# Order of a scan's tree, a low part and the gate products in a decoder block on eight cores

### Which function is being tuned?

```python
h = rmsnorm(x, norm_mix)
proj = h @ w_in            # q, keys and values of three branches, NSA gates, u (SSM input), ga, gb
# attention: compressed, selected and sliding window branches, softmax each, gated sum -> y_a
# S5: a diagonal complex scan over the sequence
def step(carry, u_c):
    bu = einsum('cbgh,gph->cbgp', u_c, B_bar)
    a_cum, x_loc = lax.associative_scan(op, (a_chunk, bu), axis=0)
    xs = x_loc + a_cum * carry[None]
    return xs[-1], real(einsum('ghp,cbgp->cbgh', Cm, xs))
y = gelu(ys + d_skip * u);  y_b = y * sigmoid(y @ w_glu)
merged = sigmoid(ga) * (y_a @ w_proj_a) + sigmoid(gb) * (y_b @ w_proj_b)
x = x + merged @ w_out
gate, val = split(causal_dwconv(rmsnorm(x, norm_ffn) @ w_up))   # width 3
x = x + (silu(gate) * val) @ w_down                             # d_ff 2816
return rmsnorm(x, norm_final)
```

### What was edited?

Four edits. The products of ones at the start go from 30 to 38. The tenth unit's low part, `lo(9)`, is made ahead of `stack(1)` and not behind it. On VectorE the tree levels 0 and 1 stay behind the second score; levels 2 and 3 now both stand behind the third score and 4 and 5 behind the fourth (before: one level behind each of the third to the sixth), and `first_block` stands behind the fifth score (before: the seventh). On TensorE the sixteen gate units are spread otherwise over the twelve steps. No arithmetic is changed.

```diff
-WARM = 30
+WARM = 38

-GATES_IN = [[0, 1], [2], [3], [4], [5], [6, 7], [8], [9, 10], [11], [12], [13, 14], [15]]
+GATES_IN = [[0, 1], [2], [3, 4], [5, 6], [7], [8], [9], [10, 11], [12], [13], [14], [15]]

             lo(8)
+            lo(9)
             stack(1)
-            lo(9)
             transition()

                 scaled(s)
-                if s < LEVELS:
-                    tree(s)
-                if s == LEVELS:
+                if s < 4:
+                    tree(2 * s - 2)
+                    tree(2 * s - 1)
+                if s == 4:
                     first_block()
```

### What does the profiler show before the change?

How to read it: one execution, slowest core, us unless ns; L and a number is a source line. 1 busy time by engine, 2 the same in 40 slices (tenths; PEclk the granted TensorE clock), 3 DMA queues, 4 the chain that set the end, 5 groups by cost and what they waited for, 6 DMA issues and landing times.

```text
span 292.1 us, 10264 instructions; the slowest of 8 cores (282.8 to 292.1 us)
## 1 busy us (share of the span) xinstructions
PE 247.4 (85%) x4537; PEld 215.4 (74%) x4537; DVE 157.9 (54%) x413; ACT 91.5 (31%) x202; POOL 65.1 (22%) x119
## 2 busy tenths in 40 slices
PE   8779999969969897999997586878787687978992
PEld 8658788859969776767686555877777687977991
DVE  0589998998595469875420100314856545740005
ACT  2897376492221974231332062001100000010000
POOL 0049010408997000000999400000000000000000
PEclk9999999988997999999999669999999888868886
DMA  6999989966198897979978958989979988988001
GB/s 139 299 356 254 297 264 310 230 183 217 47 299 242 270 314 254 320 237 309 293 223 288 321 219 328 305 273 284 302 240 289 291 270 291 288 258 281 7 2 36
DMA packets 21919, 72.52 MB, mean 248 GB/s; under 512 B 2587, under 2 KB 5147, under 8 KB 21875
## 3 DMA queue, kind: packets, MB, share of 16 engines
q1 hardware_dynamic: 21587, 71.85, 78.4%
q10 hardware_dynamic: 288, 0.03, 0.1%
HBM read 70.54 MB, written 1.33 MB: 246 GB/s over the span
## 4 chain that ended last, share of the span: by engine, by line
PE 55%; DVE 15%; issue 10%; POOL 8%; ACT 7%; DMA 3%; SPq 0%; POOLq 0%; DVEq 0%
PE bank L1050 19%; PE bank L1077 8%; PE bank L780 7%; POOL xo L151 4%; POOL tmpg L154 3%; DMA x<-in_xT 3%; PE bank L811 3%; PE bank L958 3%; DVE sm L163 3%; DVE wl L1105 3%; PE bank L966 2%; PE bank L974 2%; PE bank L752 2%; PE bank L753 2%; DVE hl L1112 1%
## 5 line engine op out<-in xcount | busy, mean ns | idle before, releaser
L1050 PE MATMUL bank<-h,w 128*64 128x66 f32 x1408 | 47.7, 232 | 13.7 <-issue 13.0
L1050 PEld LDWEIGHTS bank<-h,w 128*64 128x64 f32 x1408 | 45.8, 146 | 15.5 <-issue 14.7
L752 PE MATMUL bank<-hh,wh 128*128 128x512 f32 x64 | 25.7, 402 | 3.4 <-DVE wl L1105 3.1
L1077 PE MATMUL bank<-gg,w 128*64 128x64 f32 x704 | 25.2, 247 | 1.4 <-issue 1.4
L1077 PEld LDWEIGHTS bank<-gg,w 128*64 128x64 f32 x704 | 25.0, 162 | 1.5 <-issue 1.5
L780 PEld LDWEIGHTS bank<-hn,w 128*64 128x64 f32 x640 | 20.3, 137 | 7.5 <-issue 7.1
L754 PE MATMUL bank<-hh,wl 128*128 128x512 f32 x64 | 24.9, 390 | 0.0
L753 PE MATMUL bank<-hl,wh 128*128 128x512 f32 x64 | 24.9, 390 | 0.0
L780 PE MATMUL bank<-hn,w 128*64 128x66 f32 x640 | 22.2, 223 | 0.0
L743 ACT ACTIVATE sl<-cv 128x128 f32<-128x128 f32 x11 | 3.4, 310 | 53.9 <-DVE cv L1491 53.9
L154 POOL TENSOR_TENSOR tmpg<-xo,mul 128x128 f32<-128x128 f32 x24 | 9.1, 408 | 45.9 <-DVE xo L1379 45.3
(11 more groups left out here) (243 smaller groups left out, 470.6 us busy)
## 6 DMA issues: line engine op xcount, KB each, us to landing
w<-in_wst SPq DMA_DIRECT2D x122, 512.0 KB, 5.6
x<-in_xT SPq DMA_DIRECT2D x4, 512.0 KB, 10.1
uo<-uo_scr SPq DMA_DIRECT2D x8, 156.0 KB, 3.9
pre<-in_pre SPq DMA_DIRECT2D x1, 1010.0 KB, 9.7
u_scr<-uraw SPq DMA_DIRECT2D x1, 880.0 KB, 7.6
uc<-u_scr SPq DMA_DIRECT2D x1, 880.0 KB, 9.6
mask<-in_mask SPq DMA_DIRECT2D x1, 528.0 KB
cst<-in_cst SPq DMA_DIRECT2D x1, 327.5 KB, 12.4
```

Source lines behind the costliest of these rows:

```text
L752: M.matmul(out, s_hi, m_hi, start=first, stop=False)
L1050: ins = M.matmul(out[cols, 0:NQ], w[:, k, cols], x_[:, NQ * k:NQ * k + NQ], start=(k == 0), stop=(k == KT - 1), skip_group_check=True)
L1077: ins = M.matmul(quarter(DN_BANK + o // 4, o % 4)[cols, 0:OWN], w[:, o, cols], gg[:, k], start=(k == 0 and o % 4 == 0), stop=(k == UPC - 1 ...
```

### How long did it take before?

| | |
|---|---|
| Time, median of 2 runs | 292.45 us (291.82 to 293.07) |
| Profiled execution | 293.86 us; span of the slowest core 292.1 us |
| Spans of the eight cores | 282.8 to 292.1 us |
| Mean granted TensorE clock by core | 0.913 to 0.932 |
| TensorE busy | 247.4 us (85%) |
| VectorE, ScalarE, GpSimd busy | 157.9, 91.5, 65.1 us |
| Granted clock of core 0, 186 to 200 us, 228 to 258, 258 to 285 | 1.00, 0.81, 0.77 |
| Share of the chain that ended last | PE 55%, DVE 15%, issue 10%, POOL 8% |
| Moved by DMA | 72.5 MB, 248 GB/s over the span |

### What was predicted before the run?

TensorE, busy 85% of the span, was taken as the bound, through its waits and its clock. 3.3 + 5.0 + 3.0 - 1.5 = 9.8 us takes 292.45 to about 282.6 us, range 279.5 to 287.5.

### Faster or slower?

The edit saved 4.0% of the run time.

The change makes the kernel faster: ratio of the times after to the times before 0.9602, 95% interval 0.9526 to 0.9678. The medians are 284.13 us (11 runs) and 295.0 us (10 runs of the kernel before). The ratio leaves out disturbed executions, among them the profiled one of the kernel after, which took 285.16 us, so it is not the quotient of the medians; the five that it uses took 279.78 to 283.36 us.

A forecast was written before the change was run, and what follows sets the result against it.

The forecast's parts named there:

- The wait for GpSimd: Before the outputs: TensorE's 5.01 us wait for the end of GpSimd's eight blocks vanishes, a gain of 5.0 us.
- The clock behind that wait: Behind the GpSimd wait: clock granted at 0.50 for 9 us; without the idle time about 3 us more saved.
- The tenth unit's low part: Before V0 and V1: TensorE's 2.26 us wait goes, plus 1 to 1.5 us of lowered clock; put at 3.3 us.
- The eight products more at the start: Start: they take 1.9 to 2.5 us, at most 1 us late, absorbed by the next waits; put at 0.
- That no turn would wait for VectorE's denser steps: Scores: their waits stay covered, since maxima and exponentials arrive before the turns; no loss put for it.
- What is given back late: Beside the weight stream: TensorE runs further ahead, short gaps of 1 to 2 us recur; one more costs 1.5 us.
- The strongest way to slower: Last 60 us: lowered clock 0.8 begins at 186, costing 8 us; with other losses the kernel ends at 295 us.
- The three gains: Low part of the tenth unit 3.3 us, GpSimd wait 5.0 us, clock behind that wait 3.0 us.

### Why was the prediction right, and which steps of it missed?

Forecast were 282.6 us, a range of 279.5 to 287.5, and faster by over 2% at 0.85. Measured were 284.13 us (median) and a ratio of 0.960, which makes 280.8 us of the 292.45. The main cause of the gain is that TensorE no longer sits idle for 5.0 us until GpSimd has carried the scan through its eight blocks, and so no longer works at half clock for the 9 us behind that wait. Moving the tree and the first block alone takes 8.6 us from the stretch between the first turn and the merge products (46.2 us for 54.8, medians of the cores); with the new spread of the gates it takes the same 46.2 us.

1. **The wait for GpSimd was put at 5.0 us.** It measured 5.1: from the first turn to the outputs 45.9 us before, 40.8 after. With two levels of the tree behind each score, GpSimd starts its blocks about 7 us earlier against the turns, as forecast, and is done 2 us before it is needed, so a still earlier start would bring nothing.

2. **The clock behind that wait was put at 3.0 us.** It measured 3.6 (5.4 us for 9.0 from the outputs to the merge products; 3.1 on the mean, as two of the eight cores had the low clock for a shorter time). The granted clock there was 0.50, the lower of the two levels, 1.2 GHz of 2.4, after 5.0 us without a product. With the wait kept but filled with 22 products of ones, the clock stayed at 1.00 and the stretch took 5.4 us, so the cause is the idle time and not the place in the kernel. The Trainium skill, "TensorE: Matmul & The Clock Gate", Part 1, has the same two levels and gives half rate as the state behind idle time; the trace agrees (0.50).

3. **The tenth unit's low part was put at 3.3 us.** The wait for it, 2.2 to 2.3 us on six cores and 1.5 us on two, is gone on all of them, and with the lowered clock that four of the eight cores had behind it (0.85 to 0.93 in the 10 us around the wait on them, 1.00 now on all eight), the first query product came 3.2 us earlier, 3.0 with this part alone. In the time this part alone brought 0.7%, some 2.1 us (ratio 0.9929, 0.9873 to 0.9985); the interval does not exclude the whole 3.3 us. The one trace of it loses 1.7 us again behind the merge products (mean of the cores).

4. **The eight products more at the start were put at 0.** With 30 in place of 38 the first query product started 0.2 us later; the ratio to the kernel before was 0.968 (0.958 to 0.979), and 0.960 (0.953 to 0.968) with 38. No effect can be told from the noise.

5. **That no turn would wait for VectorE's denser steps** held, and more clearly than I expected when I tried the tree alone: the spread of the gates is not needed for it.

6. **What is given back late was put at 1.5 us, one more gap. This term was mis-sized.** The down-projection went from 27.4 to 31.3 us between the medians of its ends, 3.9 us longer; core by core it grew by 2.8 us on the mean. Its gaps without a named releaser sum to 1.1 us on the mean of the eight cores before and 4.7 us after, on core 0 three in place of one. They come every 128 product records, and only while weights stream in. TensorE reaches this stage 11.4 us earlier, the last weights are issued only 3.4 us earlier (medians of the cores), so more of the stage lies beside the stream. With the down-projection's loads cut to an eighth the gaps vanished and the stage took 25.5 us; that kernel ran in 273.9 us, 0.933 of the kernel before on the same chip. So part of the gain turned into gaps beside the stream. In them TensorE lacks its own instructions: of 660 such gaps over 0.3 us in the eight kernels traced, 654 end 1.20 to 1.65 us after a packet of 16,384 bytes on the queue that the profile calls "instruction", and one such packet comes for every 259 of TensorE's records. What in the stream holds these packets back is open. The Trainium skill, "Runtime: NRT & Kernel Launch", Instruction fetch mechanics, says that instructions come in blocks of 16 KiB, 256 instructions, and that crossing into the next is mostly hidden. The size and the period agree; "mostly hidden" does not for the up- and down-projection beside the stream, where most crossings show a gap, of up to 4.2 us, and agrees where the stream is over.

7. **The strongest way to slower**, a lowered clock of the last stages that begins earlier, did not come. From 228 to 258 us all eight cores had a granted clock of 0.77 to 0.81 before; after, cores 0, 1, 6 and 7 had 0.79 to 0.83 and cores 2 to 5 had 0.93 to 1.00. When this clock falls varies, over the cores and kernels traced from 164 us to not at all. Cores 0 and 1, 2 and 3, 4 and 5, 6 and 7 take it within 0.3 us of each other, or neither does, in all eight kernels traced. The Trainium skill, "TensorE: Matmul & The Clock Gate", Part 1, names a third level, 13/16 of full clock, that a die takes once three of its cores run dense products. The level agrees with the 0.81 of these stretches. That the whole die takes it does not: after the change cores 0 and 1 took it and cores 2 and 3 did not, nor did 4 and 5 beside 6 and 7, and the measurement decides. What sets it off no run here shows.

The terms as measured, 5.1 + 3.6 + 3.2 - 3.9, give 8.0 us, and with 0.9 us lost ahead of the turns and 0.5 us gained between the merge products and the down-projection 7.6 us, which is what the medians of the cores show (last product at 274.9 for 282.5). The three gains came out close to their forecast (11.9 for 11.3 us); the loss was over twice as large as forecast. The slowest core went from 292.1 to 283.4 us, 8.7 us. The ratio over many executions shows more, 4.0%, or 11.7 us of 295.0. The difference lies in the execution that was profiled: it took 285.16 us, 3 us more than the median of the five from which the ratio is made (282.1), while that of the kernel before, 293.86 us, is within 1% of the fastest of its kernel (291.82). In which stage these 3 us lie is open, since there is one trace of each kernel. So the forecast of 282.6 us is near the measured time, but its sum of 9.8 us lies between what the traces add up to and what the executions gained, and that it came so close is in part luck.

### What carries over to other kernels?

A wait of TensorE costs more than its length when the clock falls behind it: price the stretch behind it at both levels, from rows of the same products, before judging the change. Where an engine works alone through a serial chain that TensorE needs at the end, start it earlier by packing its predecessor's work, and compare in the trace when each operand is ready with when it is used. A gain in the middle of a kernel with a long weight stream is paid back in part, since TensorE's later stages slide under the stream, where it has gaps it would not have behind its end.

### What did the runs show of the hardware that was not expected?

- 22 products of ones in 5 us of idle time made the next 9.0 us into 5.4 us (granted clock 1.00 for 0.50), with the wait itself unchanged.
- An idle time of 2.2 to 2.3 us on six cores lowered the clock behind it on four of them (0.72 from 62 to 68 us) and not on the other two (1.00), in the same execution. Two further cores idled for 1.5 us and kept 1.00.
- Gaps of 0.3 to 4.2 us, every 128 product records of TensorE, go with the weight stream: with the stream cut short there was none in the last 48 us of the up- and down-projection on core 2, and the 704 records of the down-projection ran in one piece.
- 654 of 660 such gaps end 1.20 to 1.65 us after a packet of 16,384 bytes on the queue "instruction": TensorE waits there for its own instructions, which the profile shows only as "issue".
- The granted clock of 0.81 late in the kernel comes to the two cores of a pair (0 and 1, 2 and 3, 4 and 5, 6 and 7) within 0.3 us of each other, or to neither; after the change two of the four pairs had it.
